# A second raw buffer for the gate and up weights, and another order of the work around the output projection

**Profiler page.** The page is one execution under the profiler, slowest core; times in us unless marked ns, Lnnn a source line. Parts: engine busy times, 40 slices in busy tenths (PEclk is TensorE's granted clock), DMA queues, the critical chain, the costliest instruction groups (busy, mean ns, idle before and its releaser), DMA issues.

```text
span 1527.1 us, 29368 instructions
## 1 busy us (share of the span) xinstructions
PE 1374.7 (90%) x11340; PEld 931.5 (61%) x11340; DVE 914.0 (60%) x1537; ACT 669.3 (44%) x1499; POOL 679.0 (44%) x609
## 2 busy tenths in 40 slices
PE   6499997887999879997978999999999999999996
PEld 4245543544444436564434777787777887888885
DVE  5687784685778736665556455556655655334343
ACT  5232324556667636664334344444444444321122
POOL 3233422686567620002353355455555553261423
PEclk9799997988999999998989999999999999999998
DMA  9556643000000076773321122222222225995733
GB/s 369 212 197 227 230 150 120 1 1 1 1 1 2 1 285 231 304 240 110 103 83 57 27 85 84 84 84 66 73 79 84 84 69 153 289 289 164 233 137 118
DMA packets 142712, 195.82 MB, mean 128 GB/s; under 512 B 5163, under 2 KB 121359, under 8 KB 139975
## 3 DMA queue, kind: packets, MB, share of 16 engines
q1 hardware_dynamic: 131039, 127.36, 27.0%
q0 software_dynamic: 11520, 67.11, 11.8%
q10 hardware_dynamic: 56, 0.01, 0.0%
HBM read 168.12 MB, written 30.75 MB: 130 GB/s over the span
## 4 chain that ended last, share of the span: by engine, by line
PE 28%; DVE 10%; DMA 9%; issue 7%; ACT 6%; POOL 2%; DVEq 1%; SPq 1%; ACTq 0%
PE psum L1963 17%; PE psum L1940 5%; DVE arena L2378 4%; DMA arena<-in_w_up 4%; DMA arena<-in_cache_kv_sel,sel_idx 3%; DMA arena<-in_w_gate 3%; DVE arena L2420 2%; ACT arena L2142 2%; PE psum L1220 1%; PE psum L1232 1%; PE psum L1258 1%; ACT arena L2177 1%; DVE arena L2426 1%; PE psum L1280 1%; ACT arena L2101 1%
## 5 line engine op out<-in xcount | busy, mean ns | idle before, releaser
L1963 PE MATMUL psum<-arena 128*128 128x272 f16 x5544 | 649.4, 279 | 26.4 <-ACT arena L2177 19.3
L1963 PEld LDWEIGHTS psum<-arena 128*128 128x128 f16 x5544 | 537.9, 97 | 136.6 <-ACT arena L2177 21.9
L2378 DVE SCALAR_TENSOR_TENSOR arena<-arena 128x512 f16<-128x512 f32 x154 | 144.7, 976 | 152.0 <-ACT arena L2142 152.0
L2867 PE MATMUL psum<-arena 128*128 128x512 f16 (+1 forms) x768 | 151.0, 354 | 0.0
L2631 POOL DMA_INDIRECT arena<-in_cache_kv_cmp,cmp_idx x64 | 80.8, 1263 | 133.6 <-PE psum L2893 98.2
L1854 POOL TENSOR_TENSOR arena<-arena 128x544 f16<-128x544 f32 (+1 forms) x77 | 105.4, 1379 | 73.9 <-ACT arena L2193 72.8
L1130 POOL TENSOR_TENSOR arena<-arena 128x768 f32<-128x768 f32 (+3 forms) x96 | 131.3, 1382 | 5.0
L999 ACT ACTIVATE arena<-psum,arena 128x384 f32<-128x384 f32 (+3 forms) x192 | 104.6, 552 | 56.2 <-DVE arena L1043 25.5
L2867 PEld LDWEIGHTS psum<-arena 128*128 128x128 f16 x768 | 74.0, 97 | 72.0 <-issue 3.3
L1940 PE MATMUL psum<-arena 128*128 128x512 f16 (+1 forms) x432 | 101.2, 396 | 16.8 <-POOL arena L1813 13.3
L2142 ACT ACTIVATE arena<-arena 128x512 f16<-128x512 f32 x154 | 89.8, 622 | 35.9 <-DMA arena<-in_w_up 28.3
(11 more groups left out here) (308 smaller groups left out, 1897.3 us busy)
## 6 DMA issues: line engine op xcount, KB each, us to landing
arena<-in_w_down SPq DMA_DIRECT2D x40, 704.0 KB, 8.5
ops_dram<-arena SPq DMA_DIRECT2D x44, 272.0 KB, 4.9
arena<-ops_dram SPq DMA_DIRECT2D x4, 2992.0 KB, 11.0
arena<-in_w_gate SPq DMA_DIRECT2D x22, 512.0 KB, 4.5
arena<-in_w_up SPq DMA_DIRECT2D x22, 512.0 KB, 4.7
arena<-in_x_prompt SPq DMA_DIRECT2D x16, 512.0 KB, 5.1
arena<-in_w_in SPq DMA_DIRECT2D x8, 908.0 KB, 10.3
arena<-in_cache_kv_win SPq DMA_DIRECT2D x8, 512.0 KB, 3.2
```

The lines of the kernel that those rows point to most:

```text
L1963: ins = pe.matmul(out[:, 0:TC], w[wp][:, k, :], x[xp][:, k, c * TC:(c + 1) * TC], start=(first and k == 0 and i == 0), stop=(k == n_k - 1 ...
L2378: nc.vector.scalar_tensor_tensor(slots[w][name][1], raw_q[name], WS, slots[w][name][0], ALU.mult, ALU.subtract).then_inc(w_low, 1)
L2867: ins = pe.matmul(dst[:, 0:n], hT[s][xp][:, k, :], w_in[wp][:, k, c0:c0 + n], start=(k == 0 and i == 0), stop=(k == KD - 1 and i == 2))
```

**Old kernel.**

| | us |
|---|---|
| median of 3 runs (lowest, highest) | 1531.13 (1528.35, 1534.47) |
| the profiled execution, and its span | 1528.94, 1527.1 |
| PE busy (share of the span) | 1374.7 (90%) |
| DVE, POOL, ACT busy | 914.0, 679.0, 669.3 |
| output projection and norms | 708 to 831 |
| gate and up units | 831 to 1280 |
| down products | 1280 to about 1490 |

**Task.**

```python
def rms_norm(x, g):
    y = x * lax.rsqrt(jnp.mean(x * x, axis=-1, keepdims=True) + EPS)
    return y * g

def ffn_block(x, g_pre, g_post, w_gate, w_up, w_down):
    h = rms_norm(x, g_pre)
    f = (jax.nn.silu(h @ w_gate) * (h @ w_up)) @ w_down
    return x + rms_norm(f, g_post)

# mixed = concatenation of attention heads and pooling group, per token
x = x + rms_norm(mixed @ w_out, g_post_mix)
x = ffn_block(x, g_pre_ffn, g_post_ffn, w_gate, w_up, w_down)
```

**Modification.** Five things are changed. (1) There are two raw buffers. The first, raw_gus[0], is the old one and holds the weights of unit 0 and of all up units; the second lies where the first two extra buffers for down weights lie, and holds the gate weights of units 2, 4 and so on. load_gu(f + 1, 0) then waits until the operands of the gate unit before it have been lowered, load_gu(f + 1, 1) until those of the up unit before it have. Since the second buffer shares its place with the output weights, the loop waits for all mixed rows and residuals. (2) POOL makes mixed rows 5, 7 and 8 one place or more ahead of the sums. (3) h_sums starts its first two sums when low_left is done and the turned tile is saved, and waits for low_right only before its third. (4) For odd p, high_right stands between ACT's two norms, and DVE saves the tile before ahead of the residual and puts low_right inside it; for the last p, ACT saves the first product between the norms. (5) In the first unit both NEXT products stand ahead of the second P6, and S4 follows the P6 save.

```diff
-        raw_gu = rw(2 * KD, P)
+        raw_gus = [rw(2 * KD, P), Region(stage_at + len(SPILLED) * HALF)(2 * KD, P)]
...
-        d_raw = [kp(v) for v in d_extra + d_near[2:4] + d_side]
+        d_raw = [kp(v) for v in [d_extra[2], d_extra[0], d_extra[1]] + d_near[2:4] + d_side]
...
-        dl_loaded, gu_loaded = weight_loaded[0:NR], weight_loaded[NR]
+        dl_loaded, gu_loaded = weight_loaded[0:NR], [weight_loaded[NR], w_pool_loaded]
...
-                       ("P1", 1), ("P2", 1), ("NEXT", 0), ("P6", 1), ("P7", 1), ("P5", 1), ("P3", 1), ("NEXT", 1), ("P4", 1)]
+                       ("P1", 1), ("P2", 1), ("NEXT", 0), ("NEXT", 1), ("P6", 1), ("P7", 1), ("P5", 1), ("P3", 1), ("P4", 1)]
...
-            def load_gu(f, w):
+            def load_gu(f, w, late=False):
+                x = 1 if w == 0 and late else 0
                 for h in range(2):
-                    sp.dma_start(raw_gu[:, h * KD:(h + 1) * KD, :], w_v[w][:, :, bass.ds(f * P + h * KF * P, P)]).then_inc(gu_loaded, 16)
+                    sp.dma_start(raw_gus[x][:, h * KD:(h + 1) * KD, :], w_v[w][:, :, bass.ds(f * P + h * KF * P, P)]).then_inc(gu_loaded[x], 16)
...
+            sp.wait_ge(mix_ready, TILES)
+            sp.wait_ge(x1_done, TILES)
...
             with sp.Fori(0, KF - 1) as f:
+                sp.wait_ge(w_low, f * 14 + 7)
+                load_gu(f + 1, 0, True)
                 sp.wait_ge(w_low, f * 14 + 14)
-                load_gu(f + 1, 0)
-                sp.wait_ge(w_low, f * 14 + 21)
                 load_gu(f + 1, 1)
                 spill_three(f)
                 spill(f, "T4", 8)
...
             for i, (s, kh, m) in enumerate(d_load):
+                if i == 1:
+                    sp.wait_ge(w_low, 14 * KF - 7)
...
-                pool.wait_ge(h2_ready, g * 4 + 2)
+                pool.wait_ge(h2_ready, g * 4 + 1)
+                pool.wait_ge(h2_read, 2 * g + 1)
                 nc.gpsimd.tensor_tensor(b11, b12, b11, ALU.subtract).then_inc(h2_sums, 1)
                 pool.wait_ge(h2_sums, g * 4 + 1)
                 nc.gpsimd.tensor_tensor(b12, b22, b12, ALU.subtract).then_inc(h2_sums, 1)
                 pool.wait_ge(h2_sums, g * 4 + 2)
+                pool.wait_ge(h2_ready, g * 4 + 2)
...
             slot_mix(3)
             h_sums(0)
             slot_mix(4)
-            w_sum(0)
+            w_sum(0, raw_qs[0])
+            slot_mix(5)
             h_sums(1)
-            slot_mix(5)
             slot_mix(6)
+            slot_mix(7)
             h_sums(2)
-            slot_mix(7)
-            w_sum(1)
             slot_mix(8)
+            w_sum(1, raw_qs[0])
             h_sums(3)
             h_sums(4)
...
-            def norms(p):
+            def norms(p, between=None):
                 s, n = p % 2, rows_of(tile_at(p))
                 act.wait_ge(o_done, p + 3)
                 rms(wide(s, n), s, n, xn[s][0:n, :], lambda i: stat[0:n, 4 * s + i:4 * s + i + 1], o_std, step, "eps_ws")
+                if between is not None:
+                    between()
                 act.wait_ge(x1_done, p + 1)
...
+                if p == TILES - 1:
+                    norms(p, lambda: (act.wait_ge(p1_done, 1), save_1(0, 0, 0)))
+                elif p % 2 == 0:
+                    norms(p)
+                else:
+                    norms(p, lambda: high_right(p // 2))
...
-            act.wait_ge(p1_done, 1)
-            save_1(0, 0, 0)
+            save_u(0, 0, "P6", 0)
             w_highs(1, 1, W_OPS[6:7])
-            save_u(0, 0, "P6", 0)
             save_u(0, 0, "P5", 0)
...
-                residual(p)
                 if p % 2 == 0:
+                    residual(p)
                     dve.wait_ge(h2_ready, p * 2)
-                save(p - 1)
+                    save(p - 1)
+                else:
+                    save(p - 1)
+                    residual(p, lambda: low_right(p // 2))
                 normed(p)
                 if p % 2 == 0:
                     low_left(p // 2)
-                else:
-                    low_right(p // 2)
```

More of the change, by code:

```diff
@@ L1832, in h_sums, with w_sum @@
                 nc.gpsimd.tensor_tensor(b21, b21, b22, ALU.subtract).then_inc(h2_sums, 1)
-            def w_sum(u):
+            def w_sum(u, raw_q):
                 pool.wait_ge(w_low, u * 7 + 2)
@@ L1880, in up @@
                 if not last:
-                    w_sum(2 * f + 2)
+                    w_sum(2 * f + 2, raw_qs[1])
                 low(f, "B11", saved["11"], 1)
@@ L1892, in gate @@
                 t4(f - 1)
-                w_sum(2 * f + 1)
+                w_sum(2 * f + 1, raw_qs[0])
                 low(f - 1, "T4", saved["21"], 7)
@@ L2137, in w_highs @@
                     i = W_OPS.index(name)
+                    raw_q = raw_qs[0 if w or isinstance(u, int) and u == 0 else 1]
                     if name == "A11":
-                        act.wait_ge(gu_loaded, u * 32 + 48)
+                        if isinstance(u, int) and u == 0:
+                            act.wait_ge(gu_loaded[0], 48)
+                        elif w:
+                            act.wait_ge(gu_loaded[0], u * 16 + 64)
+                        else:
+                            act.wait_ge(gu_loaded[1], u * 16 + 16)
                     elif name[0] == "S":
@@ L2142, in w_highs, with save_s1, save_1 @@
                     nc.scalar.activation(slots[w][name][0], raw_q[name], ACT.Copy, scale=WS).then_inc(w_high, 1)
+            def save_s1(u, w):
+                for c in range(2):
+                    act.wait_ge(p1_done, u * 2 + (c + 1))
+                    save_1(u, w, c)
+            def save_1(u, w, c):
+                dst = (saved if w else gated)["11"]
+                nc.scalar.activation(dst[:, c * TC:(c + 1) * TC], bank(gu_bank(w, "P1", c))[:, 0:TC], ACT.Copy).then_inc(s1_saved, 1)
             norms(0)
@@ L2163, in ffn_act @@
                     w_highs(1, 1, W_OPS[3:6])
-            def save_s1(u, w):
-                for c in range(2):
-                    act.wait_ge(p1_done, u * 2 + (c + 1))
-                    save_1(u, w, c)
-            def save_1(u, w, c):
-                dst = (saved if w else gated)["11"]
-                nc.scalar.activation(dst[:, c * TC:(c + 1) * TC], bank(gu_bank(w, "P1", c))[:, 0:TC], ACT.Copy).then_inc(s1_saved, 1)
             def save_u(u, w, p, c):
@@ L2332, in wide, with residual @@
                 return psum[0:n, 2 * s:2 * s + 2, :].rearrange("p a n -> p (a n)")
-            def residual(p):
+            def residual(p, between=None):
                 s, n = p % 2, rows_of(tile_at(p))
```

12 lines of the change are left out of this document (6 added, 6 removed).

**Predicted.** TensorE's waits for mixed rows queued behind sums, among the first products, and in the loop behind ScalarE's wait for up weights were the bound. 17.4 + 5.5 + 18.7 = 41.6 us off gave 1489 us, range 1480 to 1506.

**After the run.** The edit saved 2.3% of the run time.

| | median us | lowest to highest | runs |
|---|---|---|---|
| before, timed beside it | 1532.8 | 1528.35 to 1536.43 | 4 |
| changed | 1497.06 | 1495.7 to 1497.58 | 4 |

The ratio is 0.9767, with a 95% interval of 0.9738 to 0.9795: faster by 35.7 us in the medians, where the forecast was 42 (1531 to 1489). The profiled execution took 1497.13 us (span 1495.3), 31.8 us less than before in the profile.

What follows compares the result with a forecast made beforehand.

Steps and rivals of the forecast that it cites:

- projections: Output projections up to the first product: mixed rows made ahead of sums end TensorE's waits, 17.4 us gained, bounds 14 and 19.5.
- first products: First FFN products: early first save and the second NEXT ahead of P6 cut waits, 5.5 us gained, bounds 3 and 7.2.
- gate and up units: Loop of ten passes: ScalarE no longer waits for up weights, so TensorE's ten gaps go, 18.7 us gained.
- What is late next is the last full group of sums: Step in the projection stretch: these sums set the first product at 813.7, 17.4 us sooner than 831.08.
- projections 11.3 us apart: Sign of being right: TensorE's projections 4 to 8 start 11.3 us apart at 10.6 us each.
- the first product 17 to 18 us sooner: Sign of being right: first product starts this much sooner, counted against the start of projection 4.
- several us of wait on L2395: Sign of being wrong: TensorE waits several us on VectorE's low halves of sums.
- Rival 1: Ahead of the first product GpSimd's stretched chain (3.4 us) becomes the bound and TensorE's clock drops (1.9): 1497 us, chance 0.19.
- 18.7 + 1.67: Upper bound of the loop's gain: ten gaps, plus the one slow pass (40.77 for 39.10) not coming back.
- 2.1 us in hand: Loop: ScalarE's P5 save could start at 1014.9, TensorE is through with P7 at 1017.0.
- rival 2: Loop gap moves to the next link, P5's save behind SiLU 11 and T4 copy; half stays: 1499 us, chance 0.11.
- Rival 4: Loop: gate load queued behind T4's spill lands too late; at 6 us slip 1539 us, chance 0.05 with like mishaps.

Runs made afterwards that it cites:

- e1: Changed kernel with only the second raw buffer kept, the old orders on GpSimd, ScalarE, VectorE and among the first products put back: 1512.58 us, ratio 0.9876.
- e4: Changed kernel with GpSimd writing only an eighth of mixed rows 7 and 8, so the last two tiles are computed wrongly: 1492.31 us, one run.
- e12: e10 with GpSimd's weight sums of the second unit held until VectorE has made the low halves of the last token sums: 1494.47 us, ratio 0.9767.
- e14: The changed kernel itself run and profiled once more, nothing altered: 1495.90 us, ratio 0.9786.
- e7: Changed kernel with the new order of the first FFN products and the early save of P1 undone: 1499.43 us.
- e2: Changed kernel with one raw buffer as before, all new orders kept: 1513.89 us, ratio 0.9891.
- e13: Changed kernel with VectorE writing, in the loop, only an eighth of the low halves of A11 and A22 (output changes): 1496.07 us, one run.
- e5: Changed kernel with VectorE, in the loop, taking P2 ahead of the low halves of A11 and A22: 1497.07 us, one run.
- e10: Changed kernel with both the moves of e3 and e6: 1494.04 us.
- e3: Changed kernel with GpSimd's last token sums ahead of the second unit's weight sums, and that unit's S1 to S3 halves after the last norms: 1495.58 us.
- e6: Changed kernel with the halves of the first unit's S1 to S4 and the load of the next weights one tile later: 1496.56 us.

**Why the prediction came out as it did.**

The time lay in the range and the direction was right. The sum was too high: 41.6 us forecast, 31.8 measured between the two profiles (35.7 in the medians, 33.4 against the 1530.47 of the seven runs beside e1). By its terms, the first three from the table above:

| term | forecast | measured |
|---|---|---|
| projections | 17.4 | 10.5 |
| first products | 5.5 | 4.8 |
| gate and up units | 18.7 | 18.0, of which 1.7 the slow pass of the earlier trace rows |
| start of projection 4, ahead of the change | 0 | -1.45 |

**The projection term failed at one step**: "What is late next is the last full group of sums", worked out with GpSimd's operations alone. I gave VectorE's part the durations that it had in the trace of before, where GpSimd mostly stood still beside it. In the changed kernel the denser GpSimd row lies on top of VectorE's. The trace of before had both cases in it:

```profile
778.44 2.48 DVE L2378 SCALAR_TENSOR_TENSOR arena<-arena 128x512 f16<-128x512 f32 x4
...
822.16 4.03 DVE L2378 SCALAR_TENSOR_TENSOR arena<-arena 128x512 f16<-128x512 f32 x3
```

Four low halves took 2.48 us with GpSimd idle, and three took 4.03 beside the last token sums, so the stretching on VectorE could have been read there before the change. After it, from 779.58 to 798.1, the long rows cost 5.14 for 2.48, 2.29 for 1.23 (as at other places), 1.28 for 0.76 and 5.00 for 2.35, each beside what it takes alone. The miss, 17.4 - 10.5 = 6.9 us, lies in two places. Counted from the start of projection 4, the weight sums start at 49.07 us (805.77 - 756.70) where the forecast had 43.85 (799.1 - 755.25): 5.2 us, behind these rows of VectorE and the 3.27 us gap that they make. From there to the first product it is 16.24 us where the forecast had 5.8 + 8.76 = 14.56: 1.7 us more. How much each row carries was not run row by row. e4 shows the mechanism (5.14 to 2.80 with the same VectorE work); e12, which keeps the engines apart at the second place and has moved the first, reaches 59.15 us, near the 58.4 that the forecast had. Two of the signs that the prediction had for being right failed by this (projections 11.3 us apart, the first product 17 to 18 us sooner), and one that it had for being wrong came: several us of wait on L2395.

**Rival 1 named the right thing and put most of it on the wrong engine.** It gave 1497 by a stretched chain on GpSimd, and the time is 1497.06. But ahead of the weight sums GpSimd had 8.74 us to spare, and the 5.2 us lost there are VectorE's. Behind them its row is stretched too (12.9 us busy for 10.2) and ends only 0.5 us ahead of VectorE's, so of the 1.7 us lost there GpSimd has its part. Neither size is the 3.4 + 1.9 us of the rival; the agreement in the total is partly luck. The rule behind it, from the Trainium skill, "SBUF — State Buffer", section "Who interferes with whom", has a VectorE operation with two SBUF inputs contend with a GpSimd operation that reads SBUF, over a port pair that is an exclusive lock. This trace agrees with its direction, for both engines: VectorE's L2401 goes from 0.62 to 1.29 or 1.70 us each, GpSimd's 128x512 sums from 1.27 to 1.6 or 2.1. It should have been in the sum and not only among the rivals.

**The first products** came near their size (4.8 us, 3.7 in e14) with a part of the reason wrong. e7 beside e14 gives the new order and the early save 1.0 us. The early save does come early: in e12, where the clock is at 1.00, it ends 2.0 us after the first product, and 60 matmuls take 7.12 us in one row. But the 2.72 us that it was to give were in these profiles taken by the clock, as in e7. e1, with the old order, has a wait of 1.13 us behind 24 matmuls of 4.55 us, which is the same 5.7 us as 2.95 + 2.72 before. What else makes up the term, beyond the new order, is open.

**The loop** went as forecast: no wait for up weights, the P5 save in time, the gate load no later than the cover. It is issued at 1042.80 in the pass that starts at 1036.40, and ScalarE waits 0.26 us for it. The upper bound, "18.7 + 1.67", took in the slow pass, which did not come back, in e2 with one buffer neither. What I had called 2.1 us in hand on ScalarE is used up: gaps of 0.16 to 0.42 us stay in nine places, and e13 shows VectorE's two low halves, 3.09 us beside GpSimd, to be their cause. That is rival 2's mechanism at a size of 2.5 us (some 4.4 by e13) and not 9.7.

**Rival 4**, gate weights late behind the T4 spill, did not happen in the changed kernel, where ScalarE's waits for gate weights are 1.3 us in all, but e5 touches it: 12.0 us in nine passes, after a move of one pair of VectorE operations. The cover over that load is thin.

Open: how far e10 and e12 are faster than the changed kernel in time, which runs that differ by 2 us and spread by 6 to 12 don't tell.

**What to carry to other kernels.**

When a change packs an engine's idle time with work, take the durations of its neighbours from rows in which both were busy, not from the trace as it stands: the idle time was what made the neighbour fast. Look for it on both engines, and give the loss to the one that has no slack. Moving one of the two rows of work moves most of the hold-up with it, as e3, e6 and e12 show; less work on either engine takes it away or shortens it (e4, e13). A second buffer for a load that waits for the operands of the load before took TensorE's waits here from 18.7 to 2.5 us, with 2.1 us in hand in the chain behind it, and added to the gain elsewhere. Before a wait is said to be gone, look at the clock ahead of it: slower matmuls can cover it, as in e7.

**What the runs showed of the hardware.**

- One and the same VectorE low half of 128x512 in f32 took 0.62 us with GpSimd idle (2.48 for four), 0.70 beside little GpSimd work (2.80), 1.29 (5.14) and 1.70 (5.09 for three) beside a full row of it.
- GpSimd's sum of 128x512 in f32 took 1.27 us as a rule and 1.6 to 2.1 in rows where VectorE worked beside it (2.07 at 810.82 in the changed kernel).
- A wait on TensorE can cost up to 3 us more in the matmuls behind it, or nothing. At 0.1164 us each, 60 take 7.0 us: 60 matmuls of the first products took 7.12 us after a gap of 1.17, 8.52 after 3.33, 8.79 after 5.12, and 9.84 and 9.99 after 3.64. In e7 the granted clock was 0.50 for the first 5.56 us behind the gap of 3.64, and in e12 it was 1.00 for all of the 7.12 us. The mean granted clock of the stretch from 822.01 to 845.30 was 0.93 in the changed kernel. After the same 3.27 us ahead of turned tile 5 a projection took 10.56 us in the changed kernel's profile and 11.71 in that of e2.
- A short gap costs more than its row shows: 9 gaps, 2.5 us in the waits, gave 4.2 us or more when they went (e13, one profile).
